# The first four down parts made inside the last up step, a rearranged opening, and no second root in the last layer

## The chip, the cores and the metric

The kernel runs on 1 core of one Trainium2 chip. The metric is the device time of one execution in microseconds. Five engines run their own instruction streams: TensorE (PE in the profile; PEld are its weight loads), VectorE (DVE), ScalarE (ACT), GpSimd (POOL) and SyncE (SP, which issues DMAs). They are ordered against each other by semaphores alone, and the whole kernel is written with explicit waits. A row whose engine ends in q (DVEq) is an engine's sequencer.

## What is computed

Two layers of a trunk over 640 tokens (128 of a prompt, 512 of a sample) and 1024 channels. Each layer: a modulated norm, a mixing stage of four branches (attention, convolution, gated MLP, pooling) from one input projection, gates, an output projection, a norm of the result that is added to x; then a modulated norm and a gated feed-forward with a three-tap convolution, again normed and added to x.

```python
def rmsnorm(x, g):
    y = xf * lax.rsqrt(jnp.mean(xf * xf, axis=-1, keepdims=True) + NORM_EPS)
    return (y * g).astype(x.dtype)

def conv_ffn(h, lp):
    up = depthwise_conv(h @ lp['ffn_up'], lp['ffn_dw'], lp['ffn_dw_b'])
    gate, val = up[..., :D_FF], up[..., D_FF:]
    return (jax.nn.silu(gate) * val) @ lp['ffn_down']

def trunk_layer(x, mod, lp, row, col, ctx):
    sh1, sc1, g1, sh2, sc2, g2 = jnp.split(mod[:, None, :], 6, axis=-1)
    h = rmsnorm(x, lp['pre_mix_g']) * (1.0 + sc1) + sh1
    mix, c_kv, k_pe = token_mixing(h, lp, row, col, ctx)
    x = x + g1 * rmsnorm(mix, lp['post_mix_g'])
    h = rmsnorm(x, lp['pre_ffn_g']) * (1.0 + sc2) + sh2
    x = x + g2 * rmsnorm(conv_ffn(h, lp), lp['post_ffn_g'])
    return x, c_kv, k_pe
```

`mod` is a projection of a conditioning vector by 6 x 1024 columns. D_MODEL is 1024, D_FF 2816, DEPTH 2.

## The kernel before

Channels lie on the 128 partitions, tokens along the free dimension: x is 8 chunks of 128 x 640. Every large product is made of three matmul passes, with each float32 operand split in a rounded high part and the remainder: weights high x data high, high x low, low x high, each in two halves of 320 tokens. So one 128 x 128 weight tile costs 6 matmuls. GpSimd makes the weight parts (`split`, lines 499 and 503) in a ring of four slots that SyncE fills with blocks of four tiles; `raw_empty`, `raw_loaded`, `w_split` and `w_used` pass a slot around. PSUM is four sets of two banks; `set_full` and `set_empty` pass a set between TensorE and the engine that evacuates it.

**Stages of a layer.** A head (h is made from x), p1 (input projection, 16 tiles), attention and the other branches, merge (a loop of 8), out, gap2 (norm and next h), up (11 steps of four tiles), down (two passes over 22 chunks of d_ff), tail (norm). All five engines run the two layers in a hardware loop (`Fori(0, DEPTH)`).

**The opening.** Sixteen tiles of the modulation weights come in four loads of four (`ada_pre`). In each load TensorE multiplies the even tiles with the conditioning vector (line 664), and VectorE makes weighted sums of the odd ones (`sum_tiles`, lines 1516 and 1518), which TensorE adds up over the partitions (line 677, "columns"). Meanwhile ScalarE squares the chunks of x as they land and VectorE adds the squares (line 1446); in VectorE's order this stands ahead of its sums for the last load. TensorE sums the squares over the partitions (line 670), VectorE takes the root by Newton steps (`inverse_root`) and builds five diagonal blocks (`diagonals`, line 1464), TensorE spreads them with ones (lines 640, 641) and ScalarE copies them out (`keep_inv_rms`, line 1048).

**The head.** `next_h` (lines 1556 to 1581) works through the eight chunks: VectorE first finishes the update of x from the norm of the stage before (`update_x`, lines 1540 and 1542; in layer 0 it adds a zeroed `yb`), then multiplies a chunk (line 1567), ScalarE rounds it (`h_hi`, line 1059), VectorE subtracts (`h_lo`, line 1577) and signals `h_ready`. TensorE's `first_group` (line 589) takes the four first p1 tiles chunk by chunk, 24 matmuls a chunk, 192 in all. SyncE waits until all eight chunks of h are ready before it loads the cached context and the third and later rounds of p1 weights (line 456).

**From up to down.** In `up_step` ScalarE evacuates a tile from PSUM into `up_x` (lines 1360 to 1362), frees the set, and starts the convolution with the middle tap (line 1374). VectorE adds the outer taps of a pair of tiles (line 1970, `up_conv`), ScalarE takes the tanh (line 1380), VectorE makes the gated product (lines 1979, 1984, `act`). For the down projection ScalarE rounds a chunk of `act` (`hi_part`, line 1394) and VectorE subtracts (`lo_part`, line 1992); a chunk's two parts live in one of two buffers `a_hi`, `a_lo`, chosen by the parity of the chunk; `b_hi`, `b_lo` serve four chunks around the ends of the passes. `down_chunk` (lines 972 to 988) waits for the chunk's weights and parts, and with the first chunk for each of the four PSUM sets, and runs 24 matmuls. In the last up step ScalarE makes parts 0 and 1 just ahead of its fourth tile and part 2 after it; TensorE's first four down chunks after chunks 0 and 1 of a pass are the first round of a hardware loop.

**The tail.** `output_norms` (lines 1474 to 1488) takes a first root for the norm of the result, and a second one, of the updated x, for the next stage. The spread of the first is copied by ScalarE; after the last layer VectorE updates x and SyncE stores it.

## Time and profile before

| | |
|---|---|
| median of 3 runs | 2522.38 us (2520.93 to 2524.18) |
| the profiled execution | 2520.67 us, of which the span of its instructions is 2518.9 us |
| TensorE busy | 2322.6 us (92%), 14742 matmuls |
| VectorE busy | 1760.6 us (70%) |
| ScalarE busy | 626.6 us (25%) |
| GpSimd busy | 1419.6 us (56%) |
| mean granted TensorE clock | 0.965 |

Times in all rows are microseconds from the start of the span of this one execution. TensorE's clock has two levels, 1.2 and 2.4 GHz; a pair of 320-column matmuls shows as 0.73 us at the lower one and 0.46 us at the upper one (matmuls overlap, so a pair's length is more than its share of the time).

### The profile page before, as it was taken

How to read it: one execution, taken by the hardware profiler on the slowest of the kernel's cores; microseconds unless marked ns; L12 is line 12 of the kernel's file. 1: busy time of each engine (PE TensorE's matmuls, PEld its weight loads, DVE VectorE, ACT ScalarE, POOL GpSimd, SP SyncE). 2: the span in 40 equal slices, each digit the busy share in tenths (PEclk: the TensorE clock that was granted, in tenths of full speed). 3: DMA queues.
4: the chain of work that ended last, by engine and by line, in shares of the span. 5: the costliest groups of instructions: out<-in, count | busy, mean ns of one | idle time of the engine just before them, and what ended most of it. 6: DMA issues, size and time to landing. Idle time of an engine off the chain costs nothing.

```text
span 2518.9 us, 43714 instructions
## 1 busy us (share of the span) xinstructions
PE 2322.6 (92%) x14742; PEld 2194.3 (87%) x14742; DVE 1760.6 (70%) x2240; ACT 626.6 (25%) x1181; POOL 1419.6 (56%) x1326
## 2 busy tenths in 40 slices
PE   6799899999988999999969889999999699999996
PEld 5796569999987999999959756899999699999985
DVE  7768775445489888866684886653556888888566
ACT  1213351111132323233221235311012222232232
POOL 1458655555554666655435777355556366665551
PEclk9999999999998999999979999999999799999997
DMA  6120103433421333322213101234334133332221
GB/s 227 52 67 14 38 18 113 124 99 117 127 88 47 122 96 124 96 67 67 70 29 93 35 12 32 74 116 127 98 119 126 38 97 121 100 102 82 75 64 53
DMA packets 100401, 212.06 MB, mean 84 GB/s; under 512 B 10176, under 2 KB 17728, under 8 KB 100288
## 3 DMA queue, kind: packets, MB, share of 16 engines
q1 hardware_dynamic: 83584, 148.97, 19.9%
q10 hardware_dynamic: 16704, 61.64, 6.9%
q8 instruction: 63, 1.03, 0.2%
q14 instruction: 50, 0.41, 0.1%
HBM read 207.66 MB, written 2.92 MB: 84 GB/s over the span
## 4 chain that ended last, share of the span: by engine, by line
PE 47%; DVE 21%; DVEq 18%; issue 6%; ACT 5%; DMA 2%; ACTq 1%; POOL 0%; SPq 0%; POOLq 0%
PE ps L570 27%; PE ps L983 9%; DVEq L1975 4%; DVEq L1521 4%; DVE ada_part L1518 4%; DVEq L1973 3%; PE ps L762 2%; PE ps L589 2%; DVE up_y L1970 2%; PE ps L846 2%; DVE sq_sum L1446 2%; DVE x L1542 1%; DVEq L1507 1%; DVE yb L1540 1%; ACT up_y L1374 1%
## 5 line engine op out<-in xcount | busy, mean ns | idle before, releaser
L499 POOL TENSOR_SCALAR w_hi<-w_raw 128x512 fp32r<-128x512 f32 x552 | 384.4, 696 | 911.3 <-PE ps L570 302.6
L503 POOL TENSOR_TENSOR w_lo<-w_raw,w_hi 128x512 fp32r<-128x512 f32 (+2 forms) x576 | 780.0, 1356 | 83.1 <-issue 5.0
L570 PE MATMUL ps<-h_hi,w_hi 128*128 128x320 f32 x2688 | 618.3, 311 | 3.1 <-POOL w_lo L503 3.1
L570 PE MATMUL ps<-h_lo,w_hi 128*128 128x320 f32 x2688 | 614.0, 310 | 0.0
L570 PE MATMUL ps<-h_hi,w_lo 128*128 128x320 f32 x2688 | 613.7, 310 | 0.0
L570 PEld LDWEIGHTS ps<-h_hi,w_hi 128*128 128x128 f32 x2688 | 449.7, 188 | 5.3 <-POOL w_lo L503 2.8
L570 PEld LDWEIGHTS ps<-h_lo,w_hi 128*128 128x128 f32 x2688 | 450.7, 188 | 0.0
L570 PEld LDWEIGHTS ps<-h_hi,w_lo 128*128 128x128 f32 x2688 | 450.6, 188 | 0.0
L1518 DVE SCALAR_TENSOR_TENSOR ada_part<-ada_raw,cond,ada_part 128x384 f32<-128x384 f32 x448 | 365.1, 855 | 17.1
L1970 DVE SCALAR_TENSOR_TENSOR up_y<-up_x,par,up_y 128x644 f32<-128x644 f32 x176 | 220.7, 1293 | 41.2 <-ACT up_y L1374 34.5
L1992 DVE TENSOR_TENSOR a_lo<-act,a_hi 128x640 fp32r<-128x640 f32 x80 | 127.8, 1601 | 108.4 <-ACT a_hi L1394 105.6
L1913 DVE SCALAR_TENSOR_TENSOR mtmp<-gate_t,ps 128x640 f32<-128x640 f32 x48 | 39.2, 817 | 173.5 <-ACT gate_t L1306 134.7
L983 PE MATMUL ps<-a_hi,w_hi 128*128 128x320 f32 x576 | 134.9, 316 | 16.8 <-DVE a_lo L1992 16.8
L1306 ACT ACTIVATE gate_t<-ps,half_gate 128x640 f32<-128x640 f32 x64 | 51.1, 798 | 332.3 <-PE ps L570 328.9
L983 PE MATMUL ps<-a_lo,w_hi 128*128 128x320 f32 x576 | 133.6, 314 | 0.0
L983 PE MATMUL ps<-a_hi,w_lo 128*128 128x320 f32 x576 | 133.4, 313 | 0.0
L1380 ACT ACTIVATE up_t<-up_y 128x644 f32<-128x644 f32 x44 | 32.7, 743 | 395.4 <-DVE up_y L1970 395.4
L983 PEld LDWEIGHTS ps<-a_hi,w_hi 128*128 128x128 f32 x576 | 98.3, 192 | 19.4 <-issue 10.7
L1394 ACT ACTIVATE a_hi<-act 128x640 fp32r (+1 forms) x80 | 58.9, 739 | 216.8 <-PE ps L983 216.4
L530 POOL TENSOR_TENSOR conv_acc<-conv_acc,conv_tmp 128x655 f32<-128x655 f32 x60 | 103.1, 1718 | 8.8
L589 PE MATMUL ps<-h_hi,w_hi 128*128 128x320 f32 x256 | 63.1, 329 | 46.4 <-DVE h_lo L1577 46.4
L983 PEld LDWEIGHTS ps<-a_lo,w_hi 128*128 128x128 f32 x576 | 98.7, 192 | 0.0
(288 smaller groups left out, 3795.3 us busy)
## 6 DMA issues: line engine op xcount, KB each, us to landing
w_raw<-in_w_lin_dram SPq DMA_DIRECT2D x360, 256.0 KB, 2.6
ada_raw<-in_w_ada_dram ACTq DMA_DIRECT2D x32, 1536.0 KB, 6.5
w_raw<-in_w_merge_dram SPq DMA_DIRECT2D x144, 256.0 KB, 2.7
ada_pre<-in_w_ada_dram ACTq DMA_DIRECT2D x4, 2048.0 KB, 18.8
w_raw<-in_w_merge_dram SPq DMA_DIRECT2D x48, 128.0 KB, 2.0
pw<-in_w_pair_dram SPq DMA_DIRECT2D x8, 640.0 KB, 3.8
x<-in_x_dram ACTq DMA_DIRECT2D x8, 320.0 KB, 14.7
out_y_dram<-x SPq DMA_DIRECT2D x8, 320.0 KB, 2.2
```

The lines of the kernel that those rows point to most:

```text
L499: pool.tensor_scalar(w_hi[:, s, 0:n * P], raw, 1.0, 0.0, ALU.mult, ALU.add)
L503: last = pool.tensor_tensor(w_lo[:, s, part], w_raw[:, s, part], w_hi[:, s, part], ALU.subtract)
L530: pool.tensor_tensor(conv_acc[:, 0, 0:CLEN], conv_acc[:, 0, 0:CLEN], dst, ALU.add)
L570: last = pe.matmul(ps[:, 2 * s + j, 0:HALF], w, a[:, j * HALF:(j + 1) * HALF], start=(k == 0 and i == 0), stop=(k == total - 1 and i == 2))
L589: last = pe.matmul(ps[:, 2 * s + j, 0:HALF], w, a[:, j * HALF:(j + 1) * HALF], start=(k == 0 and i == 0), stop=(k == DC - 1 and i == 2))
L983: last = pe.matmul(ps[:, 2 * s + j, 0:HALF], w, a[:, j * HALF:(j + 1) * HALF], start=(start and i == 0), stop=(stop and i == 2))
L1518: last = dv.scalar_tensor_tensor(out=acc[:, g, 0:n, :], in0=w, scalar=cond[:, k, g:g + 1], in1=acc[:, g, 0:n, :], op0=ALU.mult, op1=ALU.add)
L1521: dv.drain()
L1970: last = dv.scalar_tensor_tensor(out=up_y[:, j, :], in0=up_x[:, j, 1 + tap:1 + tap + CONV_TOK], scalar=col("ffn_dw", v, tap), in1=up_y[:, ...
L1973: dv.drain()
L1975: dv.drain()
L1992: dv.tensor_tensor(a_part_of(n, False), src, a_part_of(n, True), ALU.subtract).then_inc(a_ready, 1)
```

## The change

1. **Opening.** The last of the four loads has no odd tiles any more: TensorE takes all four (`pre_tiles`), VectorE makes sums for three loads and then adds the squares. TensorE puts the columns of load 0 ahead of the sums of squares, and those of loads 1 and 2 behind.
2. **First head.** In layer 0 `next_h` leaves out the eight updates of x; `yb` is not zeroed at the start. For this VectorE's loop over the two layers is written out in Python; the other engines keep theirs.
3. **Up to down.** Chunks 2 and 3 use `b_hi` and `b_lo`. In the last up step parts 0 and 1 are made ahead of the first tile, 2 and 3 ahead of the third, 4 where 2 was, and 5 after the step. TensorE's first loop round of a pass is written out, since its buffers differ.
4. **Tail.** In the last layer the second root and its diagonals are left out.

```diff
--- before.py
+++ after.py
@@ -293,7 +293,7 @@
         def a_part_of(n, hi):
-            spare = (FFC, FFC + 1, 2 * FFC - 3, 2 * FFC - 2)
+            spare = (2, 3, FFC, FFC + 1, 2 * FFC - 3, 2 * FFC - 2)
             if n in spare:
                 return (b_hi if hi else b_lo)[:, spare.index(n) % 2, :]
             return (a_hi if hi else a_lo)[:, n % 2, :]
@@ -419,7 +419,7 @@
         def pre_tiles(i):
             t = range(i * ADA_MIX // ADA_LOADS, (i + 1) * ADA_MIX // ADA_LOADS)
-            return t[0::2], t[1::2]
+            return (t, t[0:0]) if i == ADA_LOADS - 1 else (t[0::2], t[1::2])
         def mods(L, k):
@@ -664,17 +664,22 @@
                         last = pe.matmul(ps[:, 0, 2 * t:2 * t + 2], ada_pre[:, t, k * P:(k + 1) * P], cond[:, k, :],
                                          start=(k == 0), stop=(k == DC - 1))
+            def columns(i):
+                pe.wait_ge(ada_pre_summed, i + 1)
+                for n, t in enumerate(pre_tiles(i)[1]):
+                    for g in range(2):
+                        last = pe.matmul(ps[:, 0, 2 * t + g:2 * t + g + 1], ada_pre_part[:, i, g, n, :], ones[:, 0:1], start=True, stop=True)
+                return last
+            columns(0)
             pe.wait_ge(set_empty[3], 1)
             pe.wait_ge(x_summed, 1)
             for b in range(NBLK):
                 last = pe.matmul(ps[:, 6, b:b + 1], sq_sum[:, BLOCK_COL[b]:BLOCK_COL[b] + P], ones[:, 0:1], start=True, stop=True)
             last.then_inc(set_full[3], 1)
-            for i in range(ADA_LOADS):
-                pe.wait_ge(ada_pre_summed, i + 1)
-                for n, t in enumerate(pre_tiles(i)[1]):
-                    for g in range(2):
-                        last = pe.matmul(ps[:, 0, 2 * t + g:2 * t + g + 1], ada_pre_part[:, i, g, n, :], ones[:, 0:1], start=True, stop=True)
+            for i in range(1, ADA_LOADS - 1):
+                last = columns(i)
             last.then_inc(set_full[0], 1)
             with pe.Fori(0, DEPTH) as L:
                 spread(L, "head", 1, 0, L * NDIAG + 1, diag_next)
@@ -1010,9 +1015,11 @@
                     c0 = q * FFC
                     for k in (0, 1):
                         down_chunk(q, c0 + k, (c0 + k) // SLOTS, (c0 + k) % SLOTS, c0 + k, k == 0, False)
-                    with pe.Fori(0, (FFC - 6) // SLOTS) as i:
+                    for k in range(2, 6):
+                        down_chunk(q, c0 + k, (c0 + k) // SLOTS, (c0 + k) % SLOTS, c0 + k, False, False)
+                    with pe.Fori(1, (FFC - 6) // SLOTS) as i:
                         for k in range(2, 6):
-                            down_chunk(q, i * SLOTS + (c0 + k), i + (c0 + k) // SLOTS, (c0 + k) % SLOTS, c0 + k, False, False)
+                            down_chunk(q, i * SLOTS + (c0 + k), i + (c0 + k) // SLOTS, (c0 + k) % SLOTS, c0 + k + SLOTS, False, False)
                     if q == 0:
                         for k in (LAST4, LAST4 + 1):
                             down_chunk(q, k, k // SLOTS, k % SLOTS, k, False, False)
@@ -1339,10 +1346,10 @@
                 def up_step(i, first=False, last=False, keep=None, row=None, trio=None, ada_set=0):
                     for j in range(4):
                         q = j // 2
-                        if last and j == 3:
-                            hi_part(0, 0)
-                            hi_part(1, 1)
+                        if last and j % 2 == 0:
+                            hi_part(j, j)
+                            hi_part(j + 1, j + 1)
                         ac.wait_ge(set_full[j], set_use(L, "up", j, 1) + i)
                         if last and j == 3:
                             ac.sem_inc(w_used[SLOTS - 1], 1)
@@ -1375,23 +1382,23 @@
                             .then_inc(up_mid, 1)
                         if j % 2 == 1:
                             if last and j == 3:
-                                hi_part(2, 2)
+                                hi_part(4, 4)
                             ac.wait_ge(up_conv, L * FFC + (q + 3) + i * 2)
                             ac.activation(up_t[:, q, :], up_y[:, 2 * q, :], ACT.Tanh, scale=0.5).then_inc(up_tanh, 1)
                 def hi_part(n, k, i=0):
-                    if isinstance(i, int) and n in (FFC + 2, FFC + 3, 2 * FFC - 1):
+                    if isinstance(i, int) and n in (4, 5, FFC + 2, FFC + 3, 2 * FFC - 1):
                         ac.wait_ge(w_used[(n - 4) % SLOTS], ring_round(L, "down", (n - 4) // SLOTS + 2))
-                    elif n >= 2 and n not in (FFC, FFC + 1, 2 * FFC - 3, 2 * FFC - 2):
+                    elif (n >= 4 or not isinstance(i, int)) and n not in (FFC, FFC + 1, 2 * FFC - 3, 2 * FFC - 2):
                         ac.wait_ge(w_used[(n - 2) % SLOTS], ring_round(L, "down", (n - 2) // SLOTS + 2) + i)
                     if n < FFC:
                         ac.wait_ge(act_ready, L * FFC + (n + 1) + i * SLOTS)
                     src = act[:, k, :] if isinstance(k, int) else chunk(act, k)
-                    ac.activation(a_part_of(n, True), src, ACT.Copy).then_inc(a_part, 1)
+                    ac.activation(a_part_of(n if isinstance(i, int) else n + SLOTS, True), src, ACT.Copy).then_inc(a_part, 1)
                 up_step(0, first=True)
                 with ac.Fori(0, 3) as r:
@@ -1410,8 +1417,7 @@
                         if q == 1:
                             square_of_scaled(DC // 2 + s, down_sq2, L * 2 * DC + DC + DC // 2 + s)
-                for k in range(3, 2 + SLOTS):
-                    hi_part(k, k)
+                hi_part(5, 5)
                 with ac.Fori(1, (FFC - 2) // SLOTS) as i:
                     for k in range(2, 2 + SLOTS):
                         hi_part(k, i * SLOTS + k, i)
@@ -1475,6 +1481,9 @@
                 rms(L, phase, 1, 0, D_MODEL, dst)
                 full(L, phase, 3, 0)
+                if dst_next is None:
+                    dv.sem_inc(set_empty[3], 1)
+                    return
                 dv.tensor_tensor(nw_a, ps[:, 6, NBLK:2 * NBLK], rstd, ALU.mult)
                 dv.drain()
                 dv.scalar_tensor_tensor(out=nw_b, in0=ps[:, 6, 0:NBLK], scalar=2.0, in1=nw_a, op0=ALU.mult, op1=ALU.add)
@@ -1555,11 +1564,12 @@
             def next_h(L, n, n_inv, hx, inv):
-                dv.wait_ge(inv_ready, n_inv - 1)
-                update_x(0)
-                dv.drain()
-                update_x(1)
-                dv.drain()
+                if n > 0:
+                    dv.wait_ge(inv_ready, n_inv - 1)
+                    update_x(0)
+                    dv.drain()
+                    update_x(1)
+                    dv.drain()
                 dv.wait_ge(inv_ready, n_inv)
                 for c in range(DC + 1):
                     if c < DC:
@@ -1567,7 +1577,7 @@
                             last = dv.scalar_tensor_tensor(out=hx[:, c % 2, c0:c0 + m], in0=x[:, c, c0:c0 + m], scalar=mod_a[:, c, g:g + 1],
                                                            in1=inv[:, c0:c0 + m], op0=ALU.mult, op1=ALU.mult)
                         last.then_inc(t_ready, 1)
-                    if c + 2 < DC:
+                    if n > 0 and c + 2 < DC:
                         update_x(c + 2)
                         dv.drain()
                     if c >= 1:
@@ -1612,7 +1622,6 @@
             dv.sem_inc(sq_used, 1)
             dv.sem_inc(sq2_used, 1)
             dv.sem_inc(par_free, 1)
-            dv.memset(yb[:, :, :], 0.0)
             dv.memset(sq_sum[:, :], 0.0)
             dv.sem_inc(attn_ready, 1)
             dv.sem_inc(merge_sum, 1)
@@ -1623,14 +1632,13 @@
             dv.tensor_tensor(cond[:, :, :], cond[:, :, :], cond_t[:, :, :], ALU.mult).then_inc(cond_ready, 1)
             dv.drain()
-            for i in range(ADA_LOADS):
+            for i in range(ADA_LOADS - 1):
                 dv.wait_ge(ada_pre_loaded[i], 16)
-                if i == ADA_LOADS - 1:
-                    for c in range(DC):
-                        add_square(sq_sum, c % 2, 0, SQ_PRE + c)
-                    dv.sem_inc(x_summed, 1)
                 odd = pre_tiles(i)[1]
                 sum_tiles(ada_pre[:, odd.start:odd.stop:2, :], ada_pre_part[:, i, :, :, :], ada_pre_summed)
+            for c in range(DC):
+                add_square(sq_sum, c % 2, 0, SQ_PRE + c)
+            dv.sem_inc(x_summed, 1)
             full(0, "head", 3, -1)
             dv.memset(sq_sum[:, :], 0.0).then_inc(inv_ready, 1)
             dv.tensor_copy(x_sq, ps[:, 6, 0:NBLK])
@@ -1640,7 +1648,7 @@
             diagonals(diag_next)
             dv.wait_ge(x_loaded, 16 * DC)
-            with dv.Fori(0, DEPTH) as L:
+            for L in range(DEPTH):
                 dv.wait_ge(par_loaded, (L + 1) * 16)
                 dv.tensor_scalar(half_gate[:, :], par[:, PCOL["b_gate"]:PCOL["b_gate"] + 4 * DC], 0.5, None, ALU.mult)
@@ -1959,9 +1967,9 @@
                         def col(name, v, tap=0):
                             at = PCOL[name] + tap * 2 * FFC + 2 * q + v
                             return par[:, i * 4 + at:i * 4 + at + 1] if isinstance(i, int) else par[:, bass.ds(i * 4 + at, 1)]
-                        if last_step and q == 1:
-                            lo_part(0, 0)
-                            lo_part(1, 1)
+                        if last_step:
+                            lo_part(2 * q, 2 * q)
+                            lo_part(2 * q + 1, 2 * q + 1)
                         dv.wait_ge(up_mid, L * (2 * FFC) + (2 * q + 2) + i * 4)
                         for tap in (0, 2):
@@ -1974,7 +1982,7 @@
                         last.then_inc(up_conv, 1)
                         dv.drain()
                         if last_step and q == 1:
-                            lo_part(2, 2)
+                            lo_part(4, 4)
                         dv.wait_ge(up_tanh, L * FFC + (q + 1) + i * 2)
                         dv.scalar_tensor_tensor(out=up_t[:, q, :], in0=up_t[:, q, :], scalar=1.0, in1=up_y[:, 2 * q, :], op0=ALU.add, op1=ALU.mult)
                         dv.drain()
@@ -1989,7 +1997,8 @@
                     dv.wait_ge(a_part, L * 2 * FFC + (n + 1) + i * SLOTS)
                     src = act[:, k, :] if isinstance(k, int) else chunk(act, k)
-                    dv.tensor_tensor(a_part_of(n, False), src, a_part_of(n, True), ALU.subtract).then_inc(a_ready, 1)
+                    m = n if isinstance(i, int) else n + SLOTS
+                    dv.tensor_tensor(a_part_of(m, False), src, a_part_of(m, True), ALU.subtract).then_inc(a_ready, 1)
                 up_step(0, trio=late_trio(L, 2))
                 with dv.Fori(0, 3) as r:
@@ -1999,8 +2008,7 @@
                 up_step(FFC // 2 - 1, last_step=True)
-                for k in range(3, 2 + SLOTS):
-                    lo_part(k, k)
+                lo_part(5, 5)
                 with dv.Fori(1, (FFC - 2) // SLOTS - 1) as i:
                     for k in range(2, 2 + SLOTS):
                         lo_part(k, i * SLOTS + k, i)
@@ -2035,7 +2043,7 @@
                     add_products(c, L, L * 2 * DC + DC + c, down_xy, down_xy_sum, down_sq2, down_sq2_sum)
                 dv.sem_inc(sum_ready, 1)
-                output_norms(L, "tail", diag, diag_next)
+                output_norms(L, "tail", diag, diag_next if L < DEPTH - 1 else None)
             dv.wait_ge(inv_ready, DEPTH * NINV + 1)
             for c in range(DC):
```

## Rows read from the trace of the kernel before

**Rows 1.** page, the chain that ended last, by engine, as shares of the span.

```profile
PE 47%; DVE 21%; DVEq 18%; issue 6%; ACT 5%; DMA 2%; ACTq 1%; POOL 0%; SPq 0%; POOLq 0%
```

**Rows 2.** timeline, TensorE, opening: start, us, engine, line, operation, count [idle before].

```profile
15.74 27.43 PE L664 MATMUL ps<-cond,ada_pre 128*128 128x2 f32 x128 [15.74 <-DMA ada_pre<-in_w_ada_dram]
...
49.70 2.26 PE L670 MATMUL ps<-const,sq_sum 128*128 128x1 f32 x10 [6.52 <-DVEq L1447]
```

**Rows 3.** timeline, VectorE, opening and first chunks.

```profile
42.26 7.24 DVE L1446 TENSOR_TENSOR sq_sum<-sq_sum,sq 128x640 f32<-128x640 f32 x8 [4.03 <-ACT sq L1034]
...
57.03 0.59 DVE L1635 MEMSET sq_sum<- 128x640 f32 x1
...
60.43 0.82 DVE L1464 TENSOR_TENSOR diag_next<-const,small 128x640 f32<-128x640 f32 x1
...
61.95 0.83 DVE L1540 TENSOR_TENSOR yb<-yb,sq_sum 128x640 f32<-128x640 f32 x1 [0.16 <-issue]
...
65.65 1.02 DVE L1567 SCALAR_TENSOR_TENSOR hx<-x,mod_a,inv_next 128x128 f32<-128x128 f32 x2 [0.17 <-issue]
...
71.15 1.01 DVE L1577 SCALAR_TENSOR_TENSOR h_lo<-hx,mod_b,h_hi 128x128 fp32r<-128x128 f32 x2
```

**Rows 4.** timeline, ScalarE, copy of the spread root.

```profile
63.85 0.77 ACT L1048 ACTIVATE inv_next<-ps 128x128 f32<-128x128 f32 x2 [4.75 <-PE ps L641]
```

**Rows 5.** timeline, VectorE, last chunks of layer 0's head, no update between.

```profile
92.78 2.05 DVE L1577 SCALAR_TENSOR_TENSOR h_lo<-hx,mod_b,h_hi 128x128 fp32r<-128x128 f32 x2
...
94.92 1.02 DVE L1567 SCALAR_TENSOR_TENSOR hx<-x,mod_a,inv_next 128x128 f32<-128x128 f32 x2
```

**Rows 6.** timeline, TensorE, layer 0's first group and the matmuls behind it.

```profile
72.22 0.90 PE L589 MATMUL ps<-h_hi,w_hi 128*128 128x320 f32 x2 [8.40 <-DVE h_lo L1577]
...
105.52 0.46 PE L589 MATMUL ps<-h_hi,w_lo 128*128 128x320 f32 x2
...
107.48 0.56 PE L570 MATMUL ps<-h_hi,w_hi 128*128 128x320 f32 x2 [1.51 <-POOL w_lo L503]
```

**Rows 7.** chain of waits up to 140 us: start, us, what.

```profile
100.57 4.50 DMA w_raw<-in_w_lin_dram
...
107.48 28.42 PE ps L570 x192
```

**Rows 8.** timeline, ScalarE, last up step of layer 0.

```profile
1091.97 0.74 ACT L1380 ACTIVATE up_t<-up_y 128x644 f32<-128x644 f32 x1 [5.96 <-DVE up_y L1970]
...
1092.98 0.44 ACT L1362 ACTIVATE up_x<-ps 128x320 f32<-128x320 f32 x1
...
1094.44 1.34 ACT L1394 ACTIVATE a_hi<-act 128x640 fp32r<-128x640 f32 x2
...
1096.06 0.43 ACT L1362 ACTIVATE up_x<-ps 128x320 f32<-128x320 f32 x1
```

**Rows 9.** timeline, VectorE, last up step of layer 0.

```profile
1086.04 5.89 DVE L1970 SCALAR_TENSOR_TENSOR up_y<-up_x,par,up_y 128x644 f32<-128x644 f32 x4 [0.97 <-ACT up_y L1374]
...
1095.19 2.66 DVE L1992 TENSOR_TENSOR a_lo<-act,a_hi 128x640 fp32r<-128x640 f32 x2 [0.65 <-ACT a_hi L1394]
```

**Rows 10.** timeline, TensorE, first down chunk and start of the second.

```profile
1097.25 0.90 PE L983 MATMUL ps<-a_hi,w_hi 128*128 128x320 f32 x2 [5.12 <-DVE a_lo L1992]
...
1103.62 0.45 PE L983 MATMUL ps<-a_hi,w_hi 128*128 128x320 f32 x2
```

**Rows 11.** timeline, TensorE, down stage of layer 1, behind a hole.

```profile
2396.81 0.75 PE L1002 MATMUL ps<-a_hi,w_hi 128*128 128x320 f32 x2 [2.08 <-DVE a_lo L1992]
```

**Rows 12.** timeline, VectorE, its first instruction of layer 1.

```profile
1283.27 0.18 DVE L1646 TENSOR_SCALAR half_gate<-par 128x32 f32<-128x32 f32 x1 [2.36 <-issue]
```

**Rows 13.** timeline, ScalarE, copy of the spread root for layer 1.

```profile
1283.51 0.77 ACT L1048 ACTIVATE inv_next<-ps 128x128 f32<-128x128 f32 x2 [4.07 <-PE ps L641]
```

**Rows 14.** timeline, VectorE, first update of x after the last layer.

```profile
2501.83 0.82 DVE L1540 TENSOR_TENSOR yb<-yb,sq_sum 128x640 f32<-128x640 f32 x1
```

**Rows 15.** timeline, ScalarE, copy of the last spread root.

```profile
2499.76 0.77 ACT L1048 ACTIVATE sq_sum<-ps 128x128 f32<-128x128 f32 x2 [9.10 <-PE ps L641]
```

## The prediction

> **What bounds the kernel now.** I read the chain of waits first: TensorE holds not quite half of it, VectorE and its sequencer two fifths [rows 1]. TensorE's long stages (merge, up, down) are dense matmuls that this change leaves alone, so I looked for the places where TensorE stands idle and the change touches what it waits for. There are four. (a) The opening: the timelines of TensorE, VectorE and ScalarE up to 108 us [rows 2 to 7]. VectorE runs from the sums of squares through its last part of the modulation to the root, then into layer 0's first chunks, and TensorE's 192-matmul first group is fed slower than it computes. (b) The seam from the up to the down projection, once a layer [rows 8 to 10]: TensorE ends its up matmuls, stands 5.12 us, and then runs the first down chunk at the lower of its two clock levels. (c) VectorE's jump back from layer 0 to layer 1 [rows 12, 13]. (d) The tail after the last norm [rows 14, 15].
>
> **The opening.** Moved: the last load's two odd tiles go from VectorE (weighted sums) to TensorE; the columns of load 0 come ahead of the sums of squares, those of loads 1 and 2 stay behind them, those of load 3 vanish.
> TensorE's 128 records for 8 tiles took 27.43 us without a hole, 3.43 a tile [rows 2]; so no load held it up. Ten tiles end at 15.74 + 34.3 = 50.0. Load 0's columns are 8 records; ten such records take 2.26 [rows 2], so 1.8, to 51.8. The squares were added up by 49.5 [rows 3], so TensorE and not VectorE is now late: its ten sums end at 54.1, 2.2 us later than before (49.70 + 2.26 = 52.0).
> VectorE's removed part lay between the squares and its 57.03 clearing of the sums [rows 3]. It now starts this clearing at 54.1 when TensorE's sums are full, 2.9 us sooner. From there to the end of the first diagonals the old rows give 61.25 - 57.03 = 4.22, so 58.3; the columns of loads 1 and 2 (16 records, 3.6 us) are done at 57.7 beside that, so the modulation isn't late. Diagonals to ScalarE's copy of the spread root take 63.85 - 61.25 = 2.6 and the copy 0.77 [rows 3, 4]: ready at 61.7.
> Before, VectorE first ran two updates of x with a zero addend (61.95 to 65.47, [rows 3]); they are gone, so the first h chunk starts at 61.7 instead of 65.65. This is 3.95 us.
> In the loop over chunks six more updates are gone. Chunk 0 went from 65.65 to its end at 71.15 + 1.01 [rows 3]; without updates a chunk is one multiply (1.02) and one subtraction (1.01) with ScalarE between [rows 3, 5], so h of chunk 0 is ready 3.2 us after 61.7, at 64.9, and another follows every 2.1 to 2.3 us. TensorE wants 24 matmuls a chunk, at 28.42/192 = 0.148 us each [rows 7] 3.55 us: it is fed faster than it eats. The group takes 192 x 0.148 = 28.4 plus a slow start. TensorE is cold when it begins [rows 6]; at the seam such a start cost 6.37 - 3.55 = 2.8 for 24 matmuls [rows 10], here I take 2.0, between half of that and all of it. So the group ends at 95.3.
> The next matmuls began at 107.48 [rows 6], because the loads for them are issued only after all h is ready and landed 4.5 us later [rows 7]. All h is ready at about 81 now, so these loads land by 89 and GpSimd has them split before TensorE asks. Gain 107.48 - 95.3 = **12.2 us**. Bounds: 13.5 (half the slow start, and loads and sums a little sooner than I count), and 4.0 if the group stays fed as slowly as before. The memset of yb (gone) was hidden: nothing on TensorE starts before the load at 15.74 [rows 2].
>
> **The seam, twice.** Before, parts 0 and 1 were made between ScalarE's third and fourth evacuation, so TensorE got its first down operand only at 1097.25 although its up matmuls ended near 1092.1 [rows 10]. Now parts 0 and 1 are made before the first evacuation of the last step and parts 2 and 3 before the third. Parts are then not what is late. Late is the release of PSUM: the first down chunk writes all four sets, and a set is free only when ScalarE has copied the up result out.
> Price on VectorE: two subtractions, 2.66 us with GpSimd running [rows 9], ahead of the filter taps at 1086.04, which waited 0.97 for ScalarE anyway and then ran in GpSimd's shadow for 5.89 [rows 9]; so the taps end 1.0 to 1.7 later, I take 1.3. Price on ScalarE: the pair of copies, 1.34 [rows 8], now twice ahead of evacuations; the first pair sits in VectorE's delay. Behind it wait the tanh (1091.97 before) and the third and fourth evacuations, which ended at 1093.42 and 1096.49 [rows 8]. New third: 1093.5 + 1.3 + 1.34 = 1096.1; fourth: 1096.5 + 1.3 = 1097.8 (its pair was ahead of it before as well).
> TensorE: sets 0 and 1 of chunk 0 run at once, 12 matmuls to 1093.9; it waits 2.2 us for set 2, runs 6, and gets set 3 at 1097.8. At the upper level chunk 0 ends at 1098.7, at the lower level (6 x 0.267) at 1099.4. Chunk 1 began at 1103.62 [rows 10]. That is 4.2 to 4.9 us. After a hole of 2.08 us the down stage showed the lower level again, with matmul pairs of 0.73 us [rows 11]; a dozen slow ones, half of the 24 that the seam has now, cost 12 x 0.119 = 1.4, of which some lies in the wait for set 3. I take **3.7 us a layer, 7.4 in all** (2.6 to 4.9 each). Parts 4 and 5 are made while chunks 1 to 3 run (10.6 us of cover); without that cover part 4 would cost its copy and subtraction, 0.74 + 1.9 at most. From chunk 6 on the order is the old one. GpSimd's split of slot 3 is released by ScalarE about 2 us later and is needed for chunk 3, 7 us after that.
>
> **VectorE's outer loop written out.** After the last instruction of layer 0 VectorE did nothing for 2.36 us before its first of layer 1, with no semaphore named [rows 12]. Straight code leaves that out; the root for the next chunks was copied at 1284.28 [rows 13], and two updates of x stand ahead of its first use, so VectorE's earlier start passes on whole: **2.3 us** (0 if the fetch of new code stalls as long, 2.9 with the register work that goes).
> The Trainium skill speaks against this: "Advanced Engine Details and Errata", section Control Flow Timing, gives some 108 ns for a compare-and-branch. By that the written-out loop would save 0.1 us and the sum would be 2.2 us smaller; the trace differs, with its 2.36 us of idle behind this one jump.
>
> **The tail.** In the last layer VectorE made the second root and its diagonals beside TensorE's spread of the first. ScalarE had the first copied at 2500.53 [rows 15], VectorE came to the update of x at 2501.83 [rows 14]. Without the second root it starts at the copy: 1.3 less the hand-over of about 0.1 to 0.2, **1.1 us** (0.9 to 1.3); the stores behind it move along.
>
> **Sum.** 12.2 + 7.4 + 2.3 + 1.1 = 23.0 us. The profiled execution took 2520.67 (span 2518.9, 1.8 around it), so it would be 2497.7. It stands 1.7 under the median of the three runs, 2522.38; against that median I predict 2522.4 - 23.0 = **2499.4**.
>
> **Rivals.**
> 1. The seam stays bound by the evacuations and by the clock: all of chunk 0 slow and a second slow stretch after it. Each seam then brings 1.9 us. For: the 2.2 us wait stays in my own count, and [rows 11]. Against: some of the slow time lies in the wait. 2522.4 - 19.4 = 2503.0.
> 2. Layer 0's first group stays fed at the old pace, because VectorE's subtractions and GpSimd's splits hold each other up. For: single instructions of VectorE doubled there, as 2.05 us for 1.01 [rows 3, 5]. Against: only four splits fall into the group and VectorE has over 1 us of slack per chunk. The opening then brings 4.0: 2522.4 - 14.8 = 2507.6.
> 3. TensorE becomes the opening's bound more than I count, and nothing is left of the opening: 2522.4 - 10.8 = 2511.6. Its 27.43 us without a hole speak against it.
> 4. Slower than before: TensorE does not come up to its upper level in layer 0's first group, now that the chunks are fed steadily from a cold start, and stays low through the group and the 192 matmuls behind it. Place: from 64.9 us on. Price: (178 + 192) x 0.119 = 44 us, giving 2522.4 - 23 + 44 = 2543. It decides from about 200 slow matmuls on; with the first group alone slow the gain is nearly eaten (21 us), which would be the outcome of no difference. Against: this same stage was at 0.46 us a pair, the upper level, by its last matmuls before [rows 6].
>
> **Chances.** Forecast 0.64, rival 1 0.14, rival 2 0.10, rival 3 0.04, rival 4 0.03 (slower), a mixture that ends within 0.2% 0.03; the missing 0.02 lie below the range, where the written-out loop also shortens VectorE's waits. The forecast's terms, all at their better ends, gain 13.5 + 9.8 + 2.9 + 1.3 = 27.5 and give 2494.9; the three runs of before lie 3.3 us apart, which I add on that side and about half of it behind rival 2: the range is 2491 to 2509 and takes in rivals 1 and 2. A measurement of this kernel tells about 0.2%, 5 us, from no change. So faster 0.94, same 0.03, slower 0.03.
>
> **What would show it.** Right: the first h multiply near 61.7 us, the first group without holes and the matmuls behind it at 95; twice a first down chunk that begins about 0.1 us behind the last up matmul with two holes at its third and fourth set, and the second chunk 3 to 5 us sooner; no 2.36 us hole at VectorE's layer 1; the update of x right behind ScalarE's copy at the end. Wrong: a first down chunk that waits whole (parts, not PSUM, late), holes in the first group, slow pairs in it beyond the first chunk, or new idle time with no semaphore on VectorE.

## The result, and the profile after

The changed kernel took 2489.45 us in the median of four runs (2487.6 to 2490.64), beside 2522.06 for the kernel before on the same chip: a ratio of 0.9869, 95% interval 0.9852 to 0.9886. That is 32.6 us, where 23.0 were predicted; the time lies 1.5 us below the range. Four more runs later gave 2487.85 and 0.9871 (0.9854 to 0.9887). The span of the profiled execution fell from 2518.9 to 2485.8 us, by 33.1.

Where the 33.1 went is read by laying the two traces side by side and following one and the same TensorE instruction through both. It comes sooner by:

| at | sooner by, us | gained since the line above | predicted |
|---|---|---|---|
| first matmul behind layer 0's first group | 13.1 | 13.1 | 12.2 |
| last up matmul, layer 0 | 14.2 | 1.1 | 0 |
| third down chunk, layer 0 | 19.6 | 5.4 | 3.7 |
| first sums of the norm behind layer 0 | 20.8 | 1.2 | 0 |
| first matmul behind layer 1's first group | 25.0 | 4.2 | 2.3 |
| last up matmul, layer 1 | 25.35 | 0.35 | 0 |
| third down chunk, layer 1 | 30.1 | 4.8 | 3.7 |
| first sums of the last norm | 31.75 | 1.65 | 0 |
| last update of x | 33.1 | 1.3 | 1.1 |

Of the first 13.1 us 0.7 are not the change's: the first load of weights landed at 15.05 us in this trace and at 15.74 in that of the kernel before. Over the 17 traces of this study it lands between 14.5 and 16.0 us.

Timelines of the changed kernel in the opening, engine by engine (start, duration, engine, line, operation, count, idle before); they answer to [rows 2 to 7].

```profile
15.05 34.26 PE L664 MATMUL ps<-cond,ada_pre 128*128 128x2 f32 x160 [15.05 <-DMA ada_pre<-in_w_ada_dram]
49.17 1.85 PE L671 MATMUL ps<-const,ada_pre_part 128*128 128x1 f32 x8
50.88 2.27 PE L678 MATMUL ps<-const,sq_sum 128*128 128x1 f32 x10
...
64.15 0.90 PE L589 MATMUL ps<-h_hi,w_hi 128*128 128x320 f32 x2 [4.00 <-DVE h_lo L1587]
...
94.09 0.46 PE L589 MATMUL ps<-h_hi,w_lo 128*128 128x320 f32 x2
94.38 0.46 PE L570 MATMUL ps<-h_hi,w_hi 128*128 128x320 f32 x2
```

```profile
53.35 0.59 DVE L1643 MEMSET sq_sum<- 128x640 f32 x1 [3.72 <-PE ps L678]
...
60.99 2.12 DVE L1577 SCALAR_TENSOR_TENSOR hx<-x,mod_a,inv_next 128x128 f32<-128x128 f32 x4 [2.87 <-ACT inv_next L1055]
63.08 1.01 DVE L1587 SCALAR_TENSOR_TENSOR h_lo<-hx,mod_b,h_hi 128x128 fp32r<-128x128 f32 x2
```

```profile
60.19 0.77 ACT L1055 ACTIVATE inv_next<-ps 128x128 f32<-128x128 f32 x2 [3.39 <-PE ps L641]
```

The last load is done by TensorE within one run of 160 records, the first h multiply stands right behind ScalarE's copy (60.19 + 0.77 = 60.96), and the 192 matmuls of the first group run into the next ones without a hole: 94.38 where it was 107.48 [rows 6].

The seam of layer 0, TensorE, ScalarE and VectorE; it answers to [rows 8 to 10].

```profile
1077.46 0.46 PE L570 MATMUL ps<-h_hi,w_lo 128*128 128x320 f32 x2
1077.75 0.45 PE L988 MATMUL ps<-a_hi,w_hi 128*128 128x320 f32 x2
...
1081.20 0.56 PE L988 MATMUL ps<-a_hi,w_hi 128*128 128x320 f32 x2 [1.53 <-ACTq L1371]
1081.60 0.46 PE L988 MATMUL ps<-a_lo,w_hi 128*128 128x320 f32 x2
1081.90 0.46 PE L988 MATMUL ps<-a_hi,w_lo 128*128 128x320 f32 x2
1083.03 0.56 PE L988 MATMUL ps<-a_hi,w_hi 128*128 128x320 f32 x2 [0.68 <-ACTq L1371]
1083.43 0.46 PE L988 MATMUL ps<-a_lo,w_hi 128*128 128x320 f32 x2
...
1087.55 0.45 PE L988 MATMUL ps<-b_hi,w_hi 128*128 128x320 f32 x2
```

```profile
1067.99 1.35 ACT L1401 ACTIVATE a_hi<-act 128x640 fp32r<-128x640 f32 x2
...
1078.40 0.74 ACT L1387 ACTIVATE up_t<-up_y 128x644 f32<-128x644 f32 x1 [5.35 <-DVE up_y L1978]
1079.05 1.35 ACT L1401 ACTIVATE b_hi<-act 128x640 fp32r<-128x640 f32 x2
1080.30 0.26 ACT L1367 ACTIVATE up_x<-ps 128x128 f32<-128x128 f32 x1
...
1082.50 0.44 ACT L1369 ACTIVATE up_x<-ps 128x320 f32<-128x320 f32 x1
```

```profile
1070.77 1.96 DVE L2001 TENSOR_TENSOR a_lo<-act,a_hi 128x640 fp32r<-128x640 f32 x2
1073.08 5.29 DVE L1978 SCALAR_TENSOR_TENSOR up_y<-up_x,par,up_y 128x644 f32<-128x644 f32 x4 [0.35 <-ACT up_y L1381]
```

The kernel before at the same place, TensorE: its last up matmuls, the second pair of its first down chunk, and the start of its third chunk.

```profile
1091.68 0.46 PE L570 MATMUL ps<-h_hi,w_lo 128*128 128x320 f32 x2
...
1097.94 0.73 PE L983 MATMUL ps<-a_lo,w_hi 128*128 128x320 f32 x2
...
1107.14 0.45 PE L983 MATMUL ps<-a_hi,w_hi 128*128 128x320 f32 x2
```

Down now starts right behind the last up matmul and has two holes, at its third and fourth set, each ended by ScalarE's release of PSUM. Its pairs stand at 0.45 or 0.46 us, the upper clock level (0.56 for the two right behind a hole), where the first chunk had 0.73 before. ScalarE stood idle for 5.35 us ahead of its tanh, while set 2 was already full: the version below that copies it early starts at once.

The layer change and the end, VectorE, and ScalarE's last copy; they answer to [rows 12, 14, 15].

```profile
1259.28 0.82 DVE L1470 TENSOR_TENSOR diag_next<-const,small 128x640 f32<-128x640 f32 x1
1260.02 0.17 DVE L1654 TENSOR_SCALAR half_gate<-par 128x32 f32<-128x32 f32 x1
...
2468.75 0.83 DVE L1549 TENSOR_TENSOR yb<-yb,sq_sum 128x640 f32<-128x640 f32 x1 [3.99 <-ACT sq_sum L1055]
```

```profile
2467.95 0.77 ACT L1055 ACTIVATE sq_sum<-ps 128x128 f32<-128x128 f32 x2 [8.78 <-PE ps L641]
```

### The profile page after: what moved, and what is told of

Same layout as the page of the kernel before. It is cut to its first block, busy times and chain, and to the rows that moved or that the text cites. A ratio compares the mean times of both kernels' runs of the same rounds, so it can differ in the third digit from the quotient of the medians.

```text
span 2485.8 us, 43345 instructions
## 1 busy us (share of the span) xinstructions
PE 2321.6 (93%) x14766; PEld 2194.3 (88%) x14766; DVE 1734.5 (70%) x2191; ACT 626.1 (25%) x1181; POOL 1418.0 (57%) x1326
## 4 chain that ended last, share of the span: by engine, by line
PE 50%; DVE 20%; DVEq 16%; ACT 6%; issue 5%; DMA 2%; ACTq 1%; POOL 0%; POOLq 0%; SPq 0%
PE ps L570 27%; PE ps L988 8%; DVEq L1983 4%; DVEq L1530 4%; DVE ada_part L1527 4%; PE ps L589 4%; DVEq L1981 3%; PE ps L767 2%; DVE up_y L1978 2%; PE ps L851 2%; DVE sq_sum L1452 1%; DVEq L1516 1%; DVE x L1551 1%; ACT up_y L1381 1%; DVE yb L1549 1%
## 5 line engine op out<-in xcount | busy, mean ns | idle before, releaser
L988 PE MATMUL ps<-a_hi,w_hi 128*128 128x320 f32 x544 | 125.2, 311 | 12.5 <-DVE a_lo L2001 8.0
L988 PE MATMUL ps<-a_lo,w_hi 128*128 128x320 f32 x544 | 123.9, 309 | 0.0
L988 PE MATMUL ps<-a_hi,w_lo 128*128 128x320 f32 x544 | 123.9, 309 | 0.0
L988 PEld LDWEIGHTS ps<-a_hi,w_hi 128*128 128x128 f32 x544 | 90.4, 188 | 16.2 <-DVE a_lo L2001 10.7
L988 PEld LDWEIGHTS ps<-a_hi,w_lo 128*128 128x128 f32 x544 | 91.0, 188 | 0.0
```

The source lines that it names most:

```text
L988: last = pe.matmul(ps[:, 2 * s + j, 0:HALF], w, a[:, j * HALF:(j + 1) * HALF], start=(start and i == 0), stop=(stop and i == 2))
```

## Experiments: the parts by themselves

After the two traces my theory was that the four mechanisms are those of the prediction, but that the seam and the layer change are worth more than I counted, and that some gain comes from stretches at TensorE's lower clock level outside the changed places. The rival: the shares are as predicted and the rest is an interplay of the parts.

**The seam alone**, on the kernel before:

```diff
-                        if last and j == 3:
-                            hi_part(0, 0)
-                            hi_part(1, 1)
+                        if last and j % 2 == 0:
+                            hi_part(j, j)
+                            hi_part(j + 1, j + 1)
...
-                        if last_step and q == 1:
-                            lo_part(0, 0)
-                            lo_part(1, 1)
+                        if last_step:
+                            lo_part(2 * q, 2 * q)
+                            lo_part(2 * q + 1, 2 * q + 1)
```

> The kernel before with the seam part alone (parts 0 to 3 made inside the last up step). Shares of the prediction: 3.7 us a layer, 7.4 in all, ratio 0.9971, a dozen or more slow matmul pairs (0.73 us) behind the first hole. New theory, from the trace of after: chunk 1 starts 5.4 us sooner behind the last up matmul in each layer, both holes (about 1.5 and 0.7) are followed by pairs of 0.46 us only; 10.7 us in all, 0.9957. If the 2.1 us holes of the down stage with their slow stretch go by the seam's doing too, 13.4 us, 0.9947; if these have nothing to do with it, they are there as before.

Measured: ratio 0.9958 (0.9944 to 0.9972), 10.6 us. From the last up matmul to the third down chunk it took 9.9 us in layer 0 (15.3 before) and 11.25 in layer 1 (14.7 before): in layer 1 nine slow matmuls (at the lower clock level) stood behind the second hole, in layer 0 none. Neither account of the clock is right by itself: a seam of the new kind is followed by slow matmuls sometimes. The 2.08 us holes of the down stages have no slow stretch behind them in this trace, in neither layer, as in the changed kernel; so a part of the 10.6 us stands there and not at the seam.

**The opening alone**, with VectorE's outer loop written out, and its two halves: the last load on TensorE with the columns reordered, and the updates of x left out (these need the written-out loop).

```diff
-            return t[0::2], t[1::2]
+            return (t, t[0:0]) if i == ADA_LOADS - 1 else (t[0::2], t[1::2])
...
-                dv.wait_ge(inv_ready, n_inv - 1)
-                update_x(0)
+                if n > 0:
+                    dv.wait_ge(inv_ready, n_inv - 1)
+                    update_x(0)
...
-            with dv.Fori(0, DEPTH) as L:
+            for L in range(DEPTH):
```

> The kernel before with the opening's part alone: last load on TensorE, reordered columns, no updates and no clear of yb in layer 0, VectorE's outer loop written out. Shares of the prediction: 12.2 + 2.3 = 14.5 us, ratio 0.9943. New theory: the first group ends 13.1 us sooner, at 94.4, 1 more by slow stretches that fall elsewhere up to the seam, and 4.2 at the layer change: 17.3 to 18.3 us, 0.9929. The seam stands as before (5.12 us hole, slow first chunk).

> The kernel before with the first half of the opening's change alone: last load's odd tiles on TensorE, columns reordered; the updates of x in layer 0 stay. The prediction's steps: VectorE clears its sums 2.9 us sooner, and with the group fed at the old pace the opening brings 2.9 to 4.0 us, the matmuls behind the group start at 103.5 to 104.6 us; ratio 0.9986. By the trace of after 3.7 us.

> The kernel before with the other half alone: no updates of x and no clear of yb in layer 0, outer loop written out (the layer's number has to be known to leave the updates out). The prediction's steps: first h chunk 3.5 us sooner, then no holes in the group and loads issued early: 12.2 - 2.9 = 9.3 us at the start of the matmuls behind the group, so about 98.2 us there; with the 4.2 us of the layer change 13.5 us, ratio 0.9946. Rival: VectorE's subtractions and GpSimd's splits hold each other up and the group keeps its old pace: 3.5 + 4.2 = 7.7 us, 0.9969.

Measured: the opening 0.9925 (0.9908 to 0.9941), 18.9 us; the load 0.9975 (0.9965 to 0.9984), 6.3 us; the updates 0.9940 (0.9923 to 0.9956), 15.1 us. The matmuls behind layer 0's first group started at 93.81, 102.60 and 97.82, that is 13.7, 4.9 and 9.7 us sooner than at 107.48. Counted from the landing of the first load, which was at 14.86, 15.37 and 14.79 here and at 15.74 before, it is 12.8, 4.5 and 8.7. The two halves add up to 13.2, so they don't get in each other's way, and the rival that the group keeps its old pace falls: without the updates it has no hole. The load's 4.5 is a little more than I expected for it (2.9 to 4.0); beside the second trace of before (below), where the same matmuls start at 106.49 and the load lands at 15.05, it is 4.2.

```profile
102.60 0.46 PE L570 MATMUL ps<-h_hi,w_hi 128*128 128x320 f32 x2
```

```profile
97.82 0.46 PE L570 MATMUL ps<-h_hi,w_hi 128*128 128x320 f32 x2
```

The first line is the kernel with the load alone, the second the one without the updates.

**The loop alone.** Once written out, and once as two loops of one turn each, so that the jump goes but the layer stays a register:

```diff
-            with dv.Fori(0, DEPTH) as L:
+            for layer in range(DEPTH):
+                with dv.Fori(layer, layer + 1) as L:
```

> The kernel before with nothing changed but VectorE's outer loop written out. Prediction: the 2.36 us idle behind layer 0 goes and passes on whole: 2.3 us, ratio 0.9991. New theory: more than the jump goes, because holes of 0.4 us in VectorE's code with no semaphore named, which stand in layer 1's head before, go too, and the loads ahead of layer 1's second group are issued sooner: 4.2 us, 0.9983. Rival: the written-out code has to be fetched, new holes of the same kind stand at other places of layer 1: 0 to 1 us.

> The kernel before, with VectorE's outer loop replaced by two loops of one turn each behind one another: the code of both layers stands in a row as when it is written out, but the layer is still a register and every wait still counts with it. Theory: the 2.36 us idle at layer 1 come from jumping back to the loop's start; they go here too, and VectorE's first instruction of layer 1 follows within 0.2 us: 2.3 us and with the smaller holes up to 4.2, ratio 0.9991 to 0.9983. Rival: they come from the register work at the start of a turn; 1 us and more of idle is left, and the gain is under 1.3 us.

Measured: written out 0.9973 (0.9962 to 0.9984), 6.8 us; two loops 0.9968 (0.9957 to 0.9979), 8.1 us. VectorE at the layer change of the kernel with two loops:

```profile
1276.68 0.83 DVE L1464 TENSOR_TENSOR diag_next<-const,small 128x640 f32<-128x640 f32 x1
1277.42 0.18 DVE L1647 TENSOR_SCALAR half_gate<-par 128x32 f32<-128x32 f32 x1
```

The 2.36 us [rows 12] are gone with the layer still in a register: it was the jump back. The time of both is more than the predicted 2.3 us (their intervals are 4.0 to 9.6 and 5.3 to 10.8 us), but only a part of it stands at the layer change. From the first sums of the norm behind layer 0 to the first matmul behind layer 1's first group it takes 57.4 and 57.5 us in these two traces, and 59.1 to 60.8 in the four traces that keep the jump: 3.1 and 3.0 us less than the first trace of before. The rest of the 7.0 us by which the written-out loop's span is shorter lies elsewhere: 1.4 in layer 0's first down chunk, which has some 9 slow matmuls instead of some 20, 0.8 in the rest of that down stage, where two slow stretches are missing, 2.2 in layer 1 up to its last up matmul, and 0.5 are lost again behind that.

**The second root of the last layer kept**, in the changed kernel (the lines that return early are taken out):

```diff
-                if dst_next is None:
-                    dv.sem_inc(set_empty[3], 1)
-                    return
```

> The changed kernel with the second root of the last layer kept. Prediction: 1.1 us (0.9 to 1.3) slower than the changed kernel, ratio to before 0.9874 if the changed kernel is at 0.9869; the update of x comes about 1.3 us behind ScalarE's copy instead of right behind it. Rival: the tail is worth nothing because the spread sums are late themselves: 0.

Measured: 2490.42 us, 0.9884 (0.9867 to 0.9900), which is 1.0 and 2.6 above the two medians of the changed kernel: the sign of the prediction, though the runs can't tell this size from none. The trace has the term. The update of x starts at 2470.32, behind the diagonals of the root, 1.67 us behind ScalarE's copy (2467.88 + 0.77), against 0.03 in the changed kernel; 0.45 of it is idle time of VectorE within the root, with no semaphore named. So the term is real, while the time can't size it.

```profile
2468.37 0.17 DVE L1464 SCALAR_TENSOR_TENSOR small<-small 128x5 f32<-128x5 f32 x1 [0.45 <-issue]
...
2470.32 0.82 DVE L1546 TENSOR_TENSOR yb<-yb,sq_sum 128x640 f32<-128x640 f32 x1
```

The seam, the opening with its written-out loop, and the tail add up to 10.6 + 18.9 + 1.0 to 2.6 = 30.5 to 32.1 us, beside 32.6 for all of them. So nothing calls for an interplay of the parts.

## Experiments: what bounds the seam now

**Sets 2 and 3 evacuated early.** In the last up step ScalarE copies sets 2 and 3 out ahead of its first tanh: set 2 in the time in which it stood idle, set 3 right behind the last up matmul:

```diff
+                        if not (last and j in (2, 3)):
+                            evacuate(j)
...
+                            if last and j == 1:
+                                for k in (2, 3):
+                                    evacuate(k)
                             ac.wait_ge(up_conv, L * FFC + (q + 3) + i * 2)
```

> The changed kernel, but ScalarE evacuates PSUM sets 2 and 3 of the last up step before the first tanh of that step, and makes parts 2 and 3 behind that. Theory: what is late at the seam is the release of PSUM, by 1.53 + 0.68 us of holes in the first down chunk of each layer; both holes go, chunk 1 starts 2.2 us sooner behind the last up matmul, 4.4 us in two layers, ratio to before 0.985 where the changed kernel has 0.987. Rival: parts 2 to 5 and VectorE's taps are late next, holes of 1 us and more stand before chunks 2 to 4: 0 to 2 us.

> The changed kernel with the early evacuations of sets 2 and 3 once more, since its first four runs lay 2481 to 2489 us, 2.4 us below the changed kernel at their median. If the 2.2 us a layer that its trace shows at the seam hold, the median stands 4.4 us below the changed kernel, ratio 0.985; if slow stretches elsewhere take half of them back, 2 us and 0.986; no gain: 0.987.

Measured: 2485.41 (0.9865, 0.9848 to 0.9881) and 2484.23 (0.9856, 0.9839 to 0.9872). TensorE at the seam of layer 0:

```profile
1078.17 0.45 PE L988 MATMUL ps<-a_hi,w_hi 128*128 128x320 f32 x2
...
1079.92 0.46 PE L988 MATMUL ps<-a_hi,w_hi 128*128 128x320 f32 x2
...
1080.80 0.46 PE L988 MATMUL ps<-a_hi,w_hi 128*128 128x320 f32 x2
...
1081.68 0.46 PE L988 MATMUL ps<-a_hi,w_hi 128*128 128x320 f32 x2
```

ScalarE, the copies of the two sets and the tanh:

```profile
1073.36 0.26 ACT L1363 ACTIVATE up_x<-ps 128x128 f32<-128x128 f32 x1
...
1078.46 0.28 ACT L1363 ACTIVATE up_x<-ps 128x128 f32<-128x128 f32 x1 [4.30 <-PE ps L570]
...
1079.48 0.74 ACT L1395 ACTIVATE up_t<-up_y 128x644 f32<-128x644 f32 x1 [0.19 <-ACT up_x L1365]
```

The first chunk has no hole and no slow matmul, and the third begins 7.18 us behind the last up matmul in all four seams, against 9.94; none of the next dozen chunks waits. So the release of PSUM was the bound, and not the parts. The eight runs of this version average 2484.9 us, those of the changed kernel 2488.6. It is the lowest mean of this study, though 3.7 us is less than one such comparison tells from none. It is also less than the 2 x 2.76 us of the seams: in both traces of this version slow stretches stand behind 2.08 us holes of the down stages, where the changed kernel's two traces have none.

**Sets 2 and 3 released late**, behind ScalarE's centre-tap products:

```diff
-                        ac.sem_inc(set_empty[j], 1)
+                        if not (last and j >= 2):
+                            ac.sem_inc(set_empty[j], 1)
...
+                        if last and j >= 2:
+                            ac.wait_ge(up_mid, L * (2 * FFC) + (j + 1) + i * 4)
+                            ac.sem_inc(set_empty[j], 1)
```

> The changed kernel, but sets 2 and 3 of the last up step are released only behind ScalarE's centre-tap products (0.93 us each) and not behind the copies. Theory, that the release of PSUM sets the time of chunk 1: the first hole grows from 1.53 to about 2.4 us, chunk 1 starts about 0.95 us later in each layer, 1.9 us in all. If a hole of 2.4 us calls the lower clock level as a 2.08 us hole did before, 12 or more slow matmuls follow and it costs about 1.4 us more a layer.

Measured: one run, 2496.29 us. TensorE at the seam of layer 0:

```profile
1084.28 0.89 PE L988 MATMUL ps<-a_hi,w_hi 128*128 128x320 f32 x2 [2.57 <-ACTq L1386]
1084.97 0.73 PE L988 MATMUL ps<-a_lo,w_hi 128*128 128x320 f32 x2
```

The hole grew by 1.04, as it should, and slow pairs of 0.73 us follow, 7 matmuls in layer 0 and some 20 in layer 1; the third chunk came 11.8 and 13.6 us behind the last up matmul. So the lower clock level that I charged at the seam came with a longer hole, in both seams of this one trace.

## Experiments: the slow stretches elsewhere

The down stage has a hole of 2.08 us in each layer, near the end of its first pass, which this change doesn't touch. Before, it was followed by a dozen slow matmuls both times, and by none after. Two executions more, and the changed kernel moved in time by four, eight or twelve repeated small matmuls in the opening (eight in the cut below), tell whether that belongs to the kernel:

```diff
+                        for again in range(8 if t == pre_tiles(ADA_LOADS - 1)[0][0] and k == 0 else 0):
+                            pe.matmul(ps[:, 0, 2 * t:2 * t + 2], ada_pre[:, t, k * P:(k + 1) * P], cond[:, k, :], start=True, stop=True)
```

> The changed kernel again, for a second trace and beside the one with early evacuations on the same chip. If the places of the slow stretches belong to the kernel, its trace has 12 to 21 slow matmuls behind the holes at 385 and 1597 us and none behind the 2.08 us holes of the down stages, as in the first trace. If they vary from one execution to the next, some of the 2.08 us holes are followed by slow matmuls this time, the total of 107 slow matmuls moves by 12 or more, and its span by 1.4 us or more.

> The kernel before again, for a second trace. If the places of the slow stretches belong to the kernel, both 2.08 us holes of layer 0's down stage and the one of layer 1 are followed by 12 to 13 slow matmuls, as in the first trace, 161 in all. If they vary from one execution to the next, at least one of them is followed by none, and the total differs by 12 or more.

> The changed kernel with four small matmuls of the opening repeated on TensorE, which shifts everything behind by about 0.86 us (0.214 us each). If the stretches at the lower clock level behind short holes belong to the kernel's order of work, the time grows by 0.9 us and the 2.08 us holes of the down stages are followed by none, as in both traces of the changed kernel. If they depend on where in time a hole falls, some of them are followed by 12 slow matmuls (1.4 us each), and the span differs from 2485.8 + 0.9 by 1.4 us or more.

> As with four, with eight matmuls repeated: 1.7 us. Order of work: 2487.5 us of span and no slow stretch behind the 2.08 us holes. Place in time: slow stretches change sides, a multiple of about 1.4 us more or less.

> As with four, with twelve matmuls repeated: 2.6 us. Order of work: 2488.4 us of span and no slow stretch behind the 2.08 us holes. Place in time: slow stretches change sides, a multiple of about 1.4 us more or less.

Measured: the changed kernel's second trace has its slow stretches where the first has them (104 slow matmuls in stretches, 107 in the first; span 2485.7). The second trace of before (one run, 2518.75 us) differs from the first in one place of the down stages: in the first trace layer 0 has a second hole of 2.08 us, 24 us behind the first, with 12 slow matmuls; in the second trace it has smaller holes there, the largest 1.53 us, with none, and some ten slow matmuls fewer in all. So the same program can differ from one execution to the next. The kernels moved in time took 2490.97, 2491.61 and 2495.67 us, 2.4, 3.0 and 7.1 above the mean of the changed kernel's eight runs (2488.6), which themselves lie 4.0 us apart. Each repeated matmul is two records, so the shifts are 1.7, 3.4 and 5.1 us, twice what I had reckoned. The spans of their traces grew by 5.0, 3.9 and 5.3. By the order of work alone it would have been 1.7, 3.4 and 5.1; the first is 3.3 off. Of these 3.3, 1.4 stand in layer 0's seam and 1.0 in layer 1's down stage, both with slow stretches that the changed kernel's trace doesn't have. TensorE in the kernel with four repeats, behind the 2.08 us hole of layer 1:

```profile
2370.51 0.56 PE L1009 MATMUL ps<-a_hi,w_hi 128*128 128x320 f32 x2 [2.08 <-DVE a_lo L2003]
...
2372.10 0.73 PE L1009 MATMUL ps<-a_hi,w_lo 128*128 128x320 f32 x2
2372.63 0.73 PE L1009 MATMUL ps<-a_hi,w_hi 128*128 128x320 f32 x2
```

The same place in the changed kernel:

```profile
2367.00 0.56 PE L1007 MATMUL ps<-a_hi,w_hi 128*128 128x320 f32 x2 [2.09 <-DVE a_lo L2001]
...
2368.57 0.46 PE L1007 MATMUL ps<-a_hi,w_lo 128*128 128x320 f32 x2
```

Busy time of TensorE by stretches around the first of these two (from:to, length, busy time with matmuls, granted clock as a share of full speed, DMA share, GB/s):

```profile
2368.40:2370.50 2.10, 0.03 (x1) 1.00 0.11 39
2370.50:2371.90 1.40, 1.39 (x9) 1.00 0.60 164
2371.90:2375.20 3.30, 3.30 (x15) 0.52 0.03 10
```

The first place shows a granted 0.52, the lower level (1.2 of 2.4 GHz), in the 3.3 us that begin 1.4 us behind the end of the hole; TensorE was busy all the while, and the hole itself and what ran right behind it show 1.00. With the same order of work, moved by 1.7 us, a hole that had no slow stretch has one, and another hole with 12 slow matmuls, 24 us later, came with it. Over the 17 traces of this study the 2.08 us holes that every kernel has, 34 of them, were followed by 11 and more slow matmuls 17 times and by none 17 times. The new kind of seam, with its holes of 1.53 and 0.68 us, was followed by 9 to 11 slow matmuls in 5 of 14 cases, at 1.3 to 1.5 us each. So the length of a hole alone doesn't decide it. That its place in time does is what the kernels moved in time speak for; but they are one trace each, and one program's executions differ too. What decides it, these runs don't settle.

The 17 of 34 are not spread evenly. In the seven traces with the old seam 11 of 14 holes of 2.08 us have the slow stretch, in the ten with a new seam 6 of 20. So what runs ahead of a hole may have a share in it, and not the shift alone.

What a stretch costs is read from the third down chunk to the first sums of the norm. In layer 1 this takes 159.4 to 159.9 us in the seven traces with no slow matmuls behind the hole, 161.2 to 161.8 in the eight where one stretch stands there, and 160.8 in the two where a second hole with its stretch follows 24 us later. So one stretch costs some 1.6 us there, and two some 1.0: with the second, the four smaller holes of that stage (0.5, 0.85, 0.85 and 1.53 us) are gone.

## Why the prediction was too high

**The opening was right, step by step.** Ten tiles in 34.26 us (34.3), the sums behind them, VectorE's clear at 53.35 (54.1), the copy of the root ready at 60.96 (61.7), the group without holes and its end at 94.38 (95.3). The steps are uniformly 0.7 early because the first load landed at 15.05 instead of 15.74, which was luck, and the slow start was 15 matmuls (1.8 us, where I took 2.0). Rivals 2, 3 and 4 are out: pieces of VectorE did double to 2 us, but the slack covered it.

**The seam was mis-sized: 3.7 a layer, 5.4 and 4.8 in the trace.** The mechanism held, down to the two holes at the third and fourth set and ScalarE's release as their cause. Two sizes were off. I took 1.3 us for how much later VectorE's taps would end. They began 1.26 us later, counted from the last up matmul, though not for VectorE's two subtractions: these took 1.96 us instead of 2.66, and VectorE then waited another 0.35 for ScalarE's centre tap, which stands behind ScalarE's own copies of parts 0 and 1 (1.35 us). The taps then ran 5.29 us instead of 5.89. So they ended 0.65 late, and the hole was 1.53 and not 2.2. And I charged a slow dozen for each seam. Its size was right (1.3 to 1.5), but it came in 5 of 14 such seams, and in none of the changed kernel's four. I had [rows 11], one hole with slow matmuls behind it, and made a rule of it. Rival 1, which made that worse, falls with it.

**The layer change was mis-sized: 2.3 against 4.2.** The jump itself was right: 2.36 us of idle gone [rows 12], and two loops of one turn showed that the jump is the cause. With 0.3 us more around it, 2.7 of the 4.2 stand ahead of layer 1's first group, within my bound of 2.9. The other 1.5 stand inside the group, which took 33.5 us instead of 35.0 and lacks a hole of 1.40 us that TensorE had there. For this the sum had nothing, and that the jump is its cause is not shown: the group takes 34.2 and 34.3 us in the two kernels that only lose the jump and 33.4 to 35.0 in the four traces that keep it, and the second trace of before lacks the 1.40 us hole as well. Against the rule of the Trainium skill ("Advanced Engine Details and Errata", section Control Flow Timing, some 108 ns for a compare-and-branch) the trace decided: this jump back over a whole layer's code stood at 2.4 us.

**The tail was right**: 1.1 predicted, 1.3 in the trace, since the update starts 0.03 us behind the copy where I allowed 0.1 to 0.2.

**No term for the clock elsewhere.** 4.3 of the 33.1 us lie between the changed places (the lines with a predicted 0 in the table), 2.85 of them in the two down stages, where the slow stretches behind the 2.08 us holes are missing; the cause of the other 1.45 stays open. This is the step that failed: the sum held every unchanged stage constant, without a reason given, and the range took the clock as a possible loss only. Moving everything by 13 us moves every hole in time; the traces with a shift of 1.7 to 5.1 us and the same order of work are off by up to 3.3 us. The range should have had some 4 us on either side for it. With that and with the 2 x 1.4 of the seams' clock as an uncertain charge and not a certain one, it would have reached about 2484.

So of the 10.1 us that the span gained above the sum, 4.3 lie between the changed places, 2.8 at the seams, 1.9 at the layer change, 0.9 in the opening (0.7 of it the landing of the first load), and 0.2 in the tail. The time lies 1.5 us below the range, so any one of the first three would have been enough for that; the 4.3 are the largest, and the only one that the sum put at nothing as a whole. That the 2.85 are the shift's doing is not shown: the shifted traces speak for it, the uneven count by seam (11 of 14 against 6 of 20) for a share of the new order, and one program's two traces can differ as well.

## What to carry to other kernels

Where TensorE has short holes whose cost is a slow stretch behind them, treat that stretch as an uncertain charge and not as a rule, on both sides of the range and in the stages that a change doesn't touch. Size it from the whole stage, with and without it, since a slow stretch can take the place of later waits. After a wait has been removed, look at what its releaser did in the time before: here ScalarE stood idle for 5 us with a full PSUM set to copy, and reordering it took out the rest of the hole. A far jump back of a loop is worth looking for in any trace, as idle time with no semaphore behind the last instruction of a turn.

## What was not expected of the hardware

- Holes of equal length (2.08 us) in the same stage were followed by a dozen matmuls at the lower clock level in 17 of 34 cases and by none in the others; in the trace shown the clock fell some 1.5 us behind the hole's end, with TensorE busy.
- VectorE stood idle for 2.25 to 2.65 us behind its jump back in the four traces that have it, and not at all when two loops of one turn stood behind one another.
- VectorE has smaller idle times with no semaphore named, 0.4 to 0.6 us. In the kernel before, four of them stand at the same lines in both layers (lines 1460, 1913, 1458 and 1992); when VectorE's code is changed, they stand at other lines.
- A repeated matmul of 2 columns in float32 showed as two records and cost 0.43 us, not the 0.214 of one record.
